# The third mixer of a transformer kernel: convolution inputs first, taps in two sums, eight of 31 taps on TensorE

**Profiler page.** The page is one execution under the profiler, slowest core; times in us unless marked ns, Lnnn a source line. Parts: engine busy times, 40 slices in busy tenths (PEclk is TensorE's granted clock), DMA queues, the critical chain, the costliest instruction groups (busy, mean ns, idle before and its releaser), DMA issues.

```text
span 2505.3 us, 31008 instructions
## 1 busy us (share of the span) xinstructions
PE 2369.5 (95%) x10780; PEld 1895.7 (76%) x10780; DVE 1338.2 (53%) x1844; ACT 992.0 (40%) x1478; POOL 251.1 (10%) x193
## 2 busy tenths in 40 slices
PE   8999999989998799999999989999987977999998
PEld 6888887767776588888877678888875645888887
DVE  5444445556565544443455476554269985755523
ACT  4222225565566532232234444333233334433322
POOL 0000002333444100000000010000011220100000
PEclk9999999999999899999999999999998968999999
DMA  4233312232222123232232122223211211223331
GB/s 166 92 100 108 104 65 87 81 107 74 85 71 82 42 100 100 92 116 96 73 104 93 59 72 101 96 92 122 87 63 57 66 34 66 65 96 100 111 102 47
DMA packets 61604, 217.77 MB, mean 87 GB/s; under 512 B 7600, under 2 KB 12208, under 8 KB 61536
## 3 DMA queue, kind: packets, MB, share of 16 engines
q1 hardware_dynamic: 60368, 214.76, 25.5%
q10 hardware_dynamic: 1168, 2.12, 0.3%
HBM read 214.73 MB, written 2.12 MB: 87 GB/s over the span
## 4 chain that ended last, share of the span: by engine, by line
PE 82%; DVE 9%; issue 3%; ACT 2%; SPq 2%; DMA 1%; DVEq 0%; ACTq 0%; POOL 0%; POOLq 0%
PE bank L1679 25%; PE bank L1680 25%; PE bank L1681 25%; DVE m_acc L1268 3%; SPq L190 1%; PE bank L551 1%; DMA raw<-in_w_in 1%; DVE wL L1672 1%; DVE m_later L1255 1%; PE bank L541 1%; PE bank L527 1%; PE bank L599 1%; ACT m_prob L240 0%; PE bank L513 0%; PE bank L976 0%
## 5 line engine op out<-in xcount | busy, mean ns | idle before, releaser
L1679 PE MATMUL bank<-H,wH 128*128 128x512 f32 x3012 | 1202.1, 399 | 47.4 <-DVE wL L1672 18.3
L1681 PE MATMUL bank<-H,wL 128*128 128x512 f32 x3012 | 1182.8, 393 | 0.0
L1680 PE MATMUL bank<-L,wH 128*128 128x512 f32 x3012 | 1182.7, 393 | 0.0
L1672 DVE TENSOR_TENSOR wL<-raw,wH 128x1024 fp32r<-128x1024 f32 (+1 forms) x357 | 468.8, 1320 | 638.5 <-ACT wH L1667 638.4
L1679 PEld LDWEIGHTS bank<-H,wH 128*128 128x128 f32 x3012 | 572.3, 190 | 184.8 <-issue 33.6
L1681 PEld LDWEIGHTS bank<-H,wL 128*128 128x128 f32 x3012 | 571.6, 190 | 121.8
L1680 PEld LDWEIGHTS bank<-L,wH 128*128 128x128 f32 x3012 | 572.5, 190 | 119.8 <-issue 4.3
L1667 ACT ACTIVATE wH<-raw 128x1024 fp32r<-128x1024 f32 (+1 forms) x357 | 391.5, 1105 | 245.3 <-PE bank L1681 207.3
L1872 ACT ACTIVATE H<-prod 128x512 f32 (+1 forms) x88 | 55.6, 632 | 243.4 <-DVE prod L1937 243.4
L1917 DVE TENSOR_TENSOR gate_s<-bank,rstd 128x512 f32<-128x512 f32 x88 | 60.8, 690 | 107.3 <-PE bank L1681 105.5
L646 POOL TENSOR_TENSOR m_bias<-m_run,m_mask 128x256 f32<-128x256 f32 x64 | 76.3, 1230 | 406.8 <-DMA m_run<-in_rpb 406.8
(11 more groups left out here) (258 smaller groups left out, 1765.7 us busy)
## 6 DMA issues: line engine op xcount, KB each, us to landing
raw<-in_w_ffn_gu SPq DMA_DIRECT2D x88, 512.0 KB, 3.4
raw<-in_w_in SPq DMA_DIRECT2D x56, 512.0 KB, 4.5
raw<-in_w_ffn_down SPq DMA_DIRECT2D x32, 704.0 KB, 4.2
raw<-in_w_up_2a SPq DMA_DIRECT2D x44, 512.0 KB, 3.4
raw<-in_w_up_2b SPq DMA_DIRECT2D x44, 512.0 KB, 3.4
raw<-in_w_in_even SPq DMA_DIRECT2D x24, 512.0 KB, 4.5
raw<-in_w_down_2a SPq DMA_DIRECT2D x16, 704.0 KB, 4.4
raw<-in_w_down_2b SPq DMA_DIRECT2D x16, 704.0 KB, 4.1
```

The lines of the kernel that those rows point to most:

```text
L1672: dve.tensor_tensor(w_l, raw_at(st, j), w_h.bitcast(F32), ALU.subtract).then_inc(S.lo_done, 1)
L1679: pe.matmul(out, w_h, xh[:, k0 + k], start=start and k == ks[0], stop=False)
L1680: pe.matmul(out, w_h, xl[:, k0 + k], start=False, stop=False)
L1681: last = pe.matmul(out, w_l, xh[:, k0 + k], start=False, stop=stop and k == ks[-1])
```

**Timings so far.**

| | before |
|---|---|
| time, median of 3 runs | 2508.78 us (2505.46 to 2509.01) |
| profiled execution, its own time | 2507.15 us |
| span in the profile | 2505.3 us |
| TensorE matmul busy | 2369.5 us (95%), 10780 instructions |
| VectorE busy | 1338.2 us (53%), 1844 instructions |
| ScalarE busy | 992.0 us (40%) |
| GpSimd busy | 251.1 us (10%), 193 instructions |
| mean granted TensorE clock | 0.967 |
| chain that ended last, by engine | PE 82%, DVE 9%, issue 3%, ACT 2% |

**Reference program.**

```python
def stick_breaking(q, k, v):     # 8 heads of 64, blocks of 128 queries
    z = jnp.einsum("bqhd,bkhd->bhqk", qi, k) / math.sqrt(dh)
    log_beta = jax.nn.log_sigmoid(z)
    log_rest = jnp.where(before, log_beta - z, 0.0)
    later = lax.cumsum(log_rest, axis=3, reverse=True) - log_rest
    a = jnp.where(before, jnp.exp(log_beta + later), 0.0)
    return jnp.einsum("bhqk,bkhd->bqhd", a, v)

def odd_mixer(h, w_in, w_out, w_cc, b_cc, ln_g, ln_b):
    p = h @ w_in                                  # 1024 -> 5 * 512
    a, gate, q, k, v = jnp.split(p, [...], axis=-1)
    g = a * jax.nn.sigmoid(gate)
    g = causal_dwconv(g, w_cc) + b_cc             # 31 taps for each of 512 channels
    y_c = jax.nn.silu(layer_norm(g, ln_g, ln_b))
    y_d = stick_breaking(heads(q), heads(k), heads(v)).reshape(b, s, SB_WIDTH)
    return jnp.concatenate([y_c, y_d], axis=-1) @ w_out

# around it:  h = rms_norm(x, g0);  x = x + rms_norm(mix, g1);  then the gated feed-forward
```

**Change tried.** The input units of the third mixer come in another order: the convolution inputs (a and gate) of a group come ahead of its q, k and v, those of groups 0 and 1 first of all. Four units are added in which TensorE does the last eight taps of each group, with diagonal matrices of 128x128 as weights. They come in the same weight stream, and their input is the gated sequence split into a high and a low part. The other 23 taps stay on VectorE, in two alternating sums. The mask is added to the scores by a matmul with the identity. All units work on the input before normalisation: a, gate and k are scaled when they are taken out of PSUM; the scale of q is put into the sigmoids and that of v into the copy of its turned tile. GpSimd still multiplies the attention weights, now in place. The layer norm's sum of squares is accumulated by four matmuls instead of VectorE additions. Three input tiles of the projection's first four units are done early instead of two. Apart from the mixer, the sums of squares at three stage entries move from GpSimd to VectorE.

```diff
+STICK_UNITS = (("a", 0), ("g", 0), ("a", 1), ("g", 1), ("q", 0), ("k", 0), ("v", 0), ("a", 2), ("g", 2), ("q", 1), ("k", 1),
+               ("v", 1), ("c", 0), ("a", 3), ("g", 3), ("q", 2), ("k", 2), ("v", 2), ("c", 1), ("q", 3), ("k", 3), ("v", 3),
+               ("c", 2), ("c", 3))
+CC_TAPS = 31
+VE_TAPS = CC_TAPS - 8
...
 def act_sig / sig                                  # ScalarE
-        act.wait_ge(M.masked, 8 * p + (s + 1))
-        act.activation(rest[:, s % 2, 0:w], bank[4 + s % 2][:, 0:w], ACT.Sigmoid, scale=-0.125).then_inc(M.sig, 1)
+                act.wait_ge(M.scores, 8 * p + s + 1)
+                act.activation(rest[:, hh, 0:w], bank[4 + hh][:, 0:w], ACT.Sigmoid, scale=r_neg[:, i:i + 1])\
+                   .then_inc(M.sig, 1)
...
-    def dve_mask(dve, p, s):
-        dve.tensor_tensor(diag, diag, before[:], ALU.add).then_inc(M.masked, 1)
...
+        def gp_high(p):                            # ScalarE
+            act.activation(gpH[:, p % 2], gp[:, p % 2], ACT.Copy).then_inc(M.gp_hi, 1)
+        def gp_low(p):                             # VectorE
+            dve.tensor_tensor(gpL[:, p % 2], gp[:, p % 2], gpH[:, p % 2].bitcast(F32), ALU.subtract).then_inc(M.gp_lo, 1)
...
-            dve.wait_ge(M.cv, TAPS * p + n)
-            dst = acc[:] if n < TAPS - 1 else k.tile_of(cv, p)
-            dve.scalar_tensor_tensor(dst, gp[:, n:n + SEQ], w, acc[:], ALU.mult, ALU.add).then_inc(M.cv, 1)
+                w, src, dst = col("w_cc_2", 4 * n + p), gp[:, p % 2, n:n + SEQ], acc[:, n % 2]
+                wait(dve, M.cv, SUMS * p + n - 1)
+                    dve.scalar_tensor_tensor(dst, src, w, dst, ALU.mult, ALU.add).then_inc(M.cv, 1)
+        def both(p):
+            dve.tensor_tensor(cv[:, p], acc[:, 0], acc[:, 1], ALU.add).then_inc(M.cv, 1)
+        def with_pe_taps(p):
+            dve.scalar_tensor_tensor(cv[:, p], out_of("c", p), col("b_cc_2", p), cv[:, p], ALU.add, ALU.add)\
+               .then_inc(M.ev_c, 1)
...
-        k.normal_dve(dve, site, 0, DT)
...
-        def body(p, units, prev, tail):            # bodies of 5 units, a loop over p
+        gate_and_a(0)                              # written out, one order for each engine
+        gate_and_a(1)
...
+        def unit(n):                               # TensorE
+            for m in range(8):
+                wm, xm = slice(m * P, m * P + P), slice(VE_TAPS + m, VE_TAPS + m + SEQ)
+                pe.matmul(out, w_h[:, wm], gpH[:, p % 2, xm], start=m == 0, stop=False)
+                pe.matmul(out, w_h[:, wm], gpL[:, p % 2, xm], start=False, stop=False)
+                last = pe.matmul(out, w_l[:, wm], gpH[:, p % 2, xm], start=False, stop=m == 7)
+        def score(p, i):
+                pe.matmul(bank[4 + hh][:, w - P:w], identR[:], beforeR[:], start=False, stop=True).then_inc(M.scores, 1)
...
+            pe.wait_ge(M.ln_sq, n + 1)
+            pe.matmul(bank[5][:], k.ones_half[:], ln_sq[:, n % 2], start=n == 0, stop=n == 3).then_inc(M.ln_var, 1)
...
     def pool(pool):                                # GpSimd
-                pool.tensor_tensor(aw[:, s % 4, 0:w], beta[:, s % 2, 0:w], later[:, s % 2, SEQ - w + 1:SEQ + 1], ALU.mult)\
+            pool.tensor_tensor(beta[:, s % 4, 0:w], beta[:, s % 4, 0:w], later[:, s % 2, SEQ - w + 1:SEQ + 1], ALU.mult)\
...
+            def add_square2(n):                    # stage entries, VectorE
+                dve.tensor_tensor(ssq[:], square[:, 0] if n == 1 else ssq[:], square[:, n % 2], ALU.add)\
+                   .then_inc(S.ssq2_done, 1)
-        def enter_pool(pool, c, site):             # stage entries, GpSimd
-                pool.tensor_tensor(ssq[:], square[:, 0] if n == 1 else ssq[:], square[:, n % 2], ALU.add)\
```

More of the change, by code:

```diff
@@ L73, with __init__ @@
     newest = None
-    def __init__(self, dram, bodies, per, K, early=False, extra=None, split=None):
+    def __init__(self, dram, bodies, per, K, early=False, extra=None, split=None, first=None):
         self.dram, self.bodies, self.per, self.K, self.extra = dram, bodies, per, K, extra
@@ L79, in __init__ @@
                       (7, 8): (0, 1, 2, 3, 0, 1, 2)}[per, K] if split is None else split
[L80 to L83, removed]
+        self.first = self.split if first is None else first
         self.bank = {4: (0, 1, 2, 3), 5: (0, 1, 2, 3, 0), 6: (0, 1, 2, 3, 0, 1), 7: (0, 1, 2, 3, 0, 1, 2)}[per]
@@ L1087, in stick_mixer @@
 def stick_mixer(k, st, t, site):
[L1094 to L1097, removed]
+    bank, S, scratch, col = k.bank, k.S, k.scratch, k.col
+    at_unit = {unit: n for n, unit in enumerate(STICK_UNITS)}
+    FIRST_BANK = (4, 5, 6, 7)
+    PAD, SUMS = CC_TAPS - 1, VE_TAPS + 1
     k.free("m3", site.scratch)
[L1099 to L1102, removed]
+    gs = scratch("m3", "gs", [2, SEQ])
+    ar = scratch("m3", "ar", [2, SEQ])
+    gp = scratch("m3", "gp", [2, PAD + SEQ])
+    gpH = scratch("m3", "gpH", [2, PAD + SEQ], F32R)
+    gpL = scratch("m3", "gpL", [2, PAD + SEQ], F32R)
+    acc = scratch("m3", "acc", [2, SEQ])
     cv = scratch("m3", "cv", [4, SEQ])
@@ L1124, in sp @@
         sp.dma_start(before[:], t["before"]).then_inc(M.mask_loaded, 16)
[L1125 to L1151, removed]
@@ L1167, in act @@
-    def act(act, after):
-        def body(p, units, prev, tail):
[L1169 to L1224, removed]
@@ new lines, in sp, with hi, gate, take_q @@
+        with sp.Fori(1, st.bodies) as i:
+            for j in range(4):
+                k.load_unit(sp, st, i, j)
+    def act(act, after):
+        def hi(n):
+            if n < len(STICK_UNITS):
+                k.split_hi(act, st, n // 4, n % 4)
+            else:
+                k.split_hi(act, after, 0, n - len(STICK_UNITS))
+        def gate(p):
+            act.wait_ge(M.ev_g, p + 1)
+            act.activation(gs[:, p % 2], gs[:, p % 2], ACT.Sigmoid).then_inc(M.sg, 1)
+        def gp_high(p):
+            act.wait_ge(M.gp, p + 1)
+            if p == 0:
+                act.wait_ge(M.zeroed, 3)
+            if p >= 2:
+                act.wait_ge(S.mm_done, unit_done("c", p - 2))
+                act.wait_ge(M.gp_lo, p - 1)
+            act.activation(gpH[:, p % 2], gp[:, p % 2], ACT.Copy).then_inc(M.gp_hi, 1)
+        def take_q(p):
+            act.wait_ge(S.mm_done, unit_done("q", p))
+            wait(act, M.scores, 8 * p)
+            act.activation(qk[:, 0], out_of("q", p), ACT.Copy).then_inc(M.ev_q, 1)
+        def take_v(p):
+            act.wait_ge(S.mm_done, unit_done("v", p))
+            wait(act, M.v_tr, p)
+            act.activation(vT[:], out_of("v", p), ACT.Copy).then_inc(M.ev_v, 1)
+        def tokens_v(p):
+            act.wait_ge(M.v_tr, p + 1)
+            wait(act, M.pv, 8 * p)
+            for n in range(4):
+                act.activation(v_tok[:, n], bank[3][:, P * n:P * n + P], ACT.Copy, scale=r_v[:, n:n + 1])\
+                   .then_inc(M.v_ev, 1)
+        def sig(p, i):
+            w = score_tile(i)
+            for hh in range(2):
+                s = 2 * i + hh
+                act.wait_ge(M.scores, 8 * p + s + 1)
+                wait(act, M.scan, 8 * p + s - 1)
+                act.activation(rest[:, hh, 0:w], bank[4 + hh][:, 0:w], ACT.Sigmoid, scale=r_neg[:, i:i + 1])\
+                   .then_inc(M.sig, 1)
+                wait(act, M.a_tr, 4 * p + i - 1)
+                act.activation(beta[:, s % 4, 0:w], bank[4 + hh][:, 0:w], ACT.Sigmoid, scale=r_pos[:, i:i + 1])\
+                   .then_inc(M.sig, 1)
+        def take_awT(p, i):
+            w = score_tile(i)
+            act.wait_ge(M.a_tr, 4 * p + i + 1)
+            wait(act, M.pv, 8 * p + 2 * i)
+            if i < 2:
+                act.activation(awT[:, :, 0:w], bank[6][:, 0:2 * w].rearrange("p (h n) -> p h n", h=2), ACT.Copy)\
+                   .then_inc(M.a_ev, 2)
+            else:
+                for hh, b in enumerate((6, 3)):
+                    act.activation(awT[:, hh, 0:w], bank[b][:, 0:w], ACT.Copy).then_inc(M.a_ev, 1)
+        def y_high(p):
+            act.wait_ge(M.pv, 8 * p + 8)
+            act.activation(k.H[:, site.y + 4 + p], bank[7][:], ACT.Copy).then_inc(M.y_hi, 1)
+        act.wait_ge(M.mask_loaded, 16)
+        act.activation(beforeR[:], before[:], ACT.Copy).then_inc(M.rounded, 1)
+        act.activation(identR[:], k.ident[:], ACT.Copy).then_inc(M.rounded, 1)
+        hi(6)
+        gate(0)
+        gate(1)
+        hi(7)
+        gp_high(0)
+        take_q(0)
+        act.wait_ge(M.r_tr, 1)
+        strided = bank[3][:].rearrange("p (a n) -> p a n", a=4)[:, :, 0]
+        act.activation(r_v[:], strided, ACT.Copy).then_inc(M.r_ev, 1)
+        act.activation(r_pos[:], strided, ACT.Copy, scale=0.125).then_inc(M.r_ev, 1)
+        act.activation(r_neg[:], strided, ACT.Copy, scale=-0.125).then_inc(M.r_ev, 1)
+        act.wait_ge(M.r_ev, 3)
+        hi(8)
+        hi(9)
+        take_v(0)
+        sig(0, 0)
+        hi(10)
+        sig(0, 1)
+        tokens_v(0)
+        take_awT(0, 0)
+        hi(11)
+        gate(2)
+        gp_high(1)
```

(325 more changed lines are left out.)

383 lines of the change are left out of this document (115 added, 268 removed).

**Estimate beforehand.** VectorE was taken to bound the old third mixer, TensorE the new one. Savings of 10 us in the body, 8 in the layer norm and 3 in the projection, 21 together, gave 2488 us, range 2472 to 2506.

**After the run.** Faster: a run takes 1.0% less time than it did.

| | before | after |
|---|---|---|
| time, median | 2507.71 us (2505.46 to 2509.01, 4 runs) | 2480.41 us (2479.38 to 2484.82, 4 runs) |
| ratio, 95% interval | | 0.9895 (0.9878 to 0.9913) |
| profiled execution, its own time / span | 2507.15 / 2505.3 us | 2480.94 / 2478.4 us |
| mean granted TensorE clock | 0.967 | 0.981 |
| TensorE busy | 2369.5 us | 2371.3 us |

The change takes 27.3 us off, about 1% of the time; the interval of the ratio lies clear of 1. To find them, both traces are cut at the same events. The mixer's stage runs from TensorE's first column sum at its entry (1843.9 us before, 1842.1 us after) to the first copy into the next sum of squares, when the projection begins to be taken out (2092.5 and 2067.7 us): 248.6 us before, 225.6 us after, 23.0 us less.

What follows compares the result with a forecast made beforehand.

Steps and rivals of the forecast that it cites:

- VectorE's load bounds the old mixer: Third mixer's first 182 us: VectorE, busy 172.2 us, bounds; TensorE, busy 149.0, starves and its clock falls to 0.86.
- The forecast of VectorE's busy time afterwards: Same stretch of the mixer: VectorE's 172 us lose 48 (taps, mask, normalised input) and gain 18, leaving roughly 142 us.
- TensorE needs 164 us afterwards, with 8 us of stalls: Mixer's body: units 109, attention 42, mask and turned scales 5, early projection 8; with stalls 172 us instead of 182.
- The matmul price of 0.227 us: Time per TensorE product, taken beside 162 matmuls in 39.8 us; a unit of 24 costs 5.4 us, four units 22.
- TensorE now bounds: Mixer's body after the change: TensorE, needing 164 us, sets the time instead of VectorE, with roughly 142 us.
- The stretches: body 10, layer norm 8, projection 3: Savings in us by part of the third mixer's stretch, from its first weight units to its projection's end: sum 21.
- The way to the other side: Third mixer: TensorE and VectorE wait at each weight product, the added 22 us are paid in full: 2515 us; slower 0.11.

**Why the prediction was right in direction and range, and which steps missed.**

The forecast was 2488 us, in a range of 2472 to 2506 us, and the kernel took 2480.41: 21 us were forecast, 27.3 measured. The forecast gain was 23% short, and single terms of its sum missed by several microseconds, as below.

**The main cause.** Before, VectorE's work set the mixer, and TensorE starved behind it (the taps on VectorE are 45% of the chain that ended last from 1880 to 2060 us); the change takes VectorE's work away and makes TensorE do a part of it. In the mixer's body, from the second column sum to the layer norm's mean, VectorE's busy time went from 174.6 to 150.4 us, TensorE's from 155.7 to 165.1, its mean granted clock from 0.85 to 0.97, and the body from 191.4 to 175.0 us.

Moving the taps is worth about half of the gain: with seven of the eight taps of each group put back on VectorE, and everything else of the change kept, the kernel took 2491.76 us, a ratio to the old kernel of 0.9948 instead of 0.9895, or 13 us. Its stage, counted from the first column sum at the mixer's entry until the projection's results begin to be squared and summed, was 10.1 us longer in the profiled execution (the whole change took it from 248.6 to 225.6 us). The old kernel with eight taps of each group done nowhere was 15 us faster. TensorE does the moved taps at little cost: with seven of the eight tap products of each group left out of the new kernel, 19 us of matmuls, the ratio was 0.9900 instead of 0.9895, and the stage 3.3 us shorter.

The other half is put down to the rest of the rewriting, which is in part argued: the old kernel with only the normalised copy left out (and with it the scaling of three of the four groups) was 6 us faster (9.4 us in the stage of the profiled execution), the layer norm is 4.6 us shorter and the projection behind it 3.3 us. The parts can't be added: on the old kernel, fewer taps and no copy shortened the stage by 19.5 and 9.4 us, together more than the 23.0 of the whole change. The new order of the input units and the mask as a matmul were not tried by themselves.

**VectorE's load bounds the old mixer: right, though not for every microsecond.** The old kernel with 32 taps left out, which took 24 us off its tap time, lost 15 us, 19.5 us in its stage. The forecast of VectorE's busy time afterwards was 142 us; it was 150.4 (in windows of their own each, 172.2 and 174.6 us before). What went was sized right: taps 31 us, mask 8, normalised copy 11, together 50 where 48 were forecast. What came was sized too small: VectorE's busy time fell by 24.2 us only, so 26 us came where 18 were forecast, among them 7 us for the weight splits instead of 5. The kept operations cost nearly what they had: a tap 855 ns on average, the weight split 1269 ns against 1218.

**TensorE needs 164 us afterwards, with 8 us of stalls: right in size.** The trace has 165.08 us busy and 9.9 us idle in the 174.95 us of the body. But the stalls aren't spread over the weight products: 7.3 of the 9.9 us are one wait at the end. The matmul price of 0.227 us held (0.23 in the chain), since TensorE ran at granted clock 1.00 up to 2011 us; the 162 matmuls in 39.8 us that it was put beside give 0.246, at clock 0.92.

**"TensorE now bounds": right for most of the stage, wrong as a whole.** Up to the last tap product it does: with seven of VectorE's taps left out, that product starts after 174.8 us instead of 174.9. But VectorE is close behind: with seven tap products left out on TensorE (19 us) the same mark comes 9.4 us earlier, and with both left out 15.5 us earlier. What decides the stage is a later mark, the end of one split of the next projection's weights on VectorE, for which TensorE waits once, 7.3 us in the new kernel. Counted from the first column sum at the mixer's entry:

| new kernel, changed by | end of that split, us | from there to the layer norm's mean, us |
|---|---|---|
| nothing | 184.9 | 19.2 |
| seven taps of each group back on VectorE, off TensorE | 193.8 | 19.9 |
| seven tap products of each group left out on TensorE | 182.1 | 18.9 |
| seven taps of each group left out on VectorE | 184.2 | 20.9 |
| both left out | 173.4 | 21.3 |

In one profiled execution each, less on TensorE alone gives 2.8 us at this mark, less on VectorE alone 0.7, both together 11.5: each engine covers for the other, and more work on VectorE delays the mark at once. The 19 to 21 us behind it follow neither load. There the last score pair goes through four engines, one behind the other. That the fixed order of the engines holds this part is read from the chain of waits and is only argued: no kernel with another order was tried. So the 19 us of matmuls taken away gave no measurable time (0.9900 against 0.9895), and both loads together 6 us.

**The stretches: body 10, layer norm 8, projection 3.** Here 21 us were forecast and 24.4 measured. Cut at the layer norm's mean, the body lost 16.5 us and the layer norm 4.6; together 21.1 where 18 were forecast. So the body's term was sized too small and the layer norm's too large; part of that is the cut, since the forecast put the end of the old body at 2057 us, while the old layer norm's mean began at 2064.4. The way from the mean to the logarithm, with the sum of squares on TensorE, became 3.4 us shorter (6.3 us instead of 9.7), and the overlap of the last steps gave 1.2 (two of the four last activations stand ahead of the projection instead of all four, 1.34 us instead of 2.56). The projection lost 3.3 us against 3. The other 2.6 of the 26.9 us between the spans lie outside: 0.8 behind the projection, and 1.8 ahead of the stage. The runs don't show these 1.8 to come from the change: four more kernels with the same code up to there reached the stage at 1840.3 to 1845.6 us, against 1842.1 in the new kernel and 1843.9 in the old one.

**The way to the other side: the old stalls stay and the four units of 22 us are paid on top.** It did not happen: of the 17.6 us of TensorE's waits for the turned attention weights 0.4 are left. The 2515 us that it was to give don't follow from its own terms either: 22 us on top of the old time, less the 11 us of layer norm and projection, would be about 2520.

**The moved sums of squares were left out of the sum: right.** From the start of the first column sum to that of the second at the mixer's entry it takes 28.1 us after and 28.0 before, with VectorE now doing the additions that GpSimd had done.

**What to carry to other kernels.**

When one engine is full and another starves beside it, moving work pays by what the starving engine can do in its gaps: here 19 us of added matmuls cost about 3 us of the stage, and putting the same taps back on VectorE cost 10. After such a move look for the balance: with TensorE busy for 94% and VectorE for 86% of the stage's body, relief of one alone gave next to nothing (the stage was 3.3 us shorter with less on TensorE and 2.3 us longer with less on VectorE), and of both 8.1 us. What remains is the end of the stage, where a chain of 19 to 21 us through four engines followed neither load; whether another order of instructions would shorten it was not tried.

**What the runs showed of the hardware.**

TensorE's granted clock fell where TensorE idled. In the old mixer TensorE was busy 155.7 of 191.4 us and its mean granted clock was 0.85; in the new one it was busy 165.1 of 175.0 us at 0.97. After the one gap of 7 us at 2020 us the granted clock is 0.50 from 2027 to 2031 us, the lower level (1.2 GHz), and the chain of the kernel after shows matmuls of the projection at 0.43 us each, where at the full level (2.4 GHz, granted clock 1.00 up to 2011 us) they take 0.23:

```profile
2027.00:2031.00 4.00, 3.88 (x9) 2.81 (x9) 0.00 (x0) 0.00 (x0) 0.00 (x0) 0.50 0.41 131
```

```profile
2025.75 1.23 DVE wL L1858
2027.12 0.77 PE bank L1865
2027.88 0.43 PE bank L1866
2028.31 0.43 PE bank L1867
```

The Trainium skill ("TensorE: Matmul & The Clock Gate", Part 1: The HAM clock gate) describes a clock that is throttled by default and released by activity, with a level of 1.2 GHz and one of 2.4; the trace agrees, with 0.43 and 0.23 us.

GpSimd's products stretch VectorE's operations. In the old kernel the same taps took from 722 to 1645 ns, with a median of 752. In the kernel after, the tap operations (min, median and max in ns, first and last start) show it, and so do the rows of VectorE and GpSimd that run at the same time:

```profile
L1375 DVE SCALAR_TENSOR_TENSOR m_acc<-m_gp,cols,m_acc x84: 735/742/1777, 1878.3 to 2024.4; 128x512 f32<-128x512 f32 x84
```

```profile
1916.51 3.60 POOL L1695 TENSOR_TENSOR m_beta<-m_beta,m_later 128x512 f32<-128x512 f32 x2 [4.72 <-DVE m_later L1392]
```

```profile
1917.44 3.88 DVE L1375 SCALAR_TENSOR_TENSOR m_acc<-m_gp,cols,m_acc 128x512 f32<-128x512 f32 x3
1922.98 2.73 DVE L1375 SCALAR_TENSOR_TENSOR m_acc<-m_gp,cols,m_acc 128x512 f32<-128x512 f32 x4
1909.88 2.20 DVE L1373 TENSOR_SCALAR m_acc<-m_gp,cols 128x512 f32<-128x512 f32 x2
1984.03 0.87 DVE L1373 TENSOR_SCALAR m_acc<-m_gp,cols 128x512 f32<-128x512 f32 x2
```

Three taps beside the two products took 3.88 us, four taps without any 2.73 us. GpSimd seems to be slowed too, in one case each: two of its products of 128x256 took 2.17 us at 1899.85 us, beside scans, gating and taps, and 1.57 us at 1981.96 us, where VectorE idled for 0.66 us of them. The Trainium skill ("SBUF — State Buffer", SBUF: two separate sides) says that the two engines share one pair of ports, which a VectorE operation with two SBUF inputs or a GpSimd operation holds for its whole length. The trace agrees for the tap, which reads two tensors. It is not the only one slowed: two operations that read one tensor (L1373, the first tap of each sum) took 2.20 us beside products at 1909.88 us and 0.87 us without at 1984.03 us. What the products would cost on VectorE instead was not tried.
